# A two-block transformer at fp32 accuracy: GpSimd makes its half of each weight remainder in four instructions of 256 columns instead of one of 1024

### What is the reference?

```python
# first block, each of 2 layers
lat = lat + 0.5 * ml[2] * _swiglu(_modulate(lat, norm_ffn1_g[l], ml[0], ml[1]), *ffn1)
out_lat, _, _ = _token_mixer(_modulate(lat, norm_mix_g[l], ml[3], ml[4]), *mix_w, s_f, s_b)
lat = lat + 0.5 * ml[8] * _swiglu(_modulate(lat, norm_ffn2_g[l], ml[6], ml[7]), *ffn2)
# second block, each of 2 layers
proj = h @ w_in_even[i]            # or w_in_odd
x = x + y                          # y: retention and window attention, or axial attention
x = x + jnp.square(jax.nn.relu(h @ w_mlp_up[layer])) @ w_mlp_down[layer]
```

### What was edited?

The one `tensor_tensor` of POOL over blocks 4 to 7 becomes a loop of four, one for each block, of 256 columns. The semaphore is raised by the last of them only, so what TensorE and SP wait for has the same meaning as before. The wait in front is unchanged too, and stands before the first of the four.

```diff
             def split_lo(slot, j):
                 pool.wait_ge(hi_ready, slot * 2 + 2)
-                pool.tensor_tensor(WL[:, j, 4:8, :], RAW[:, j, 4:8, :], WH[:, j, 4:8, :].bitcast(F32), ALU.subtract)\
-                    .then_inc(lo_ready[1], 1)
+                for kb in range(4, KB):
+                    ins = pool.tensor_tensor(WL[:, j, kb, :], RAW[:, j, kb, :], WH[:, j, kb, :].bitcast(F32), ALU.subtract)
+                ins.then_inc(lo_ready[1], 1)
```

### What does the profiler show before the change?

How to read it: one execution, slowest core, us unless ns; L and a number is a source line. 1 busy time by engine, 2 the same in 40 slices (tenths; PEclk the granted TensorE clock), 3 DMA queues, 4 the chain that set the end, 5 groups by cost and what they waited for, 6 DMA issues and landing times. The chain is left out here.

```text
span 2780.7 us, 43733 instructions
## 1 busy us (share of the span) xinstructions
PE 2652.1 (95%) x17305; PEld 2349.3 (84%) x17305; DVE 1202.7 (43%) x1774; ACT 1093.0 (39%) x1515; POOL 690.5 (25%) x276
## 2 busy tenths in 40 slices
PE   6999998999999999999999999889999999996999
PEld 3788777988888888888878888879999999995999
DVE  3222224237652222252222248654447566634644
ACT  2322233534334222243222246535674544443433
POOL 0222221220012222212222213113433334440443
PEclk8999999999999999999999999899999999997999
DMA  6343362330024333433333434124554344540454
GB/s 235 136 169 130 129 164 106 137 131 7 31 78 158 136 133 130 144 116 130 133 135 136 150 115 154 75 100 151 182 181 145 129 164 178 184 171 31 167 182 152
DMA packets 58502, 376.47 MB, mean 135 GB/s; under 512 B 6223, under 2 KB 12007, under 8 KB 14216
## 3 DMA queue, kind: packets, MB, share of 16 engines
q1 hardware_dynamic: 56988, 371.51, 37.3%
q10 hardware_dynamic: 1388, 3.16, 0.7%
HBM read 370.44 MB, written 3.16 MB: 134 GB/s over the span
## 5 line engine op out<-in xcount | busy, mean ns | idle before, releaser
L1645 POOL TENSOR_TENSOR WL<-RAW,WH 128x1024 fp32r<-128x1024 f32 x272 | 690.3, 2538 | 2077.3 <-ACT WH L1196 2077.3
L1196 ACT ACTIVATE WH<-RAW 128x1024 fp32r<-128x1024 f32 x544 | 545.6, 1050 | 983.6 <-PE PSA L549 980.7
L1668 DVE TENSOR_TENSOR WL<-RAW,WH 128x1024 fp32r<-128x1024 f32 x272 | 348.4, 1281 | 1148.9 <-ACT WH L1196 1148.6
L547 PE MATMUL PSA<-HH,WH 128*128 128x512 f32 (+1 forms) x1664 | 601.0, 361 | 16.5 <-DVE HL L1799 8.6
L548 PE MATMUL PSA<-HL,WH 128*128 128x512 f32 (+1 forms) x1664 | 591.7, 356 | 0.0
L549 PE MATMUL PSA<-HH,WL 128*128 128x512 f32 (+1 forms) x1664 | 590.8, 355 | 0.0
L547 PE MATMUL PSA<-GH,WH 128*128 128x256 f32 (+1 forms) x1640 | 525.2, 320 | 8.7 <-DVE GL L1686 8.4
L548 PE MATMUL PSA<-GL,WH 128*128 128x256 f32 (+1 forms) x1640 | 517.0, 315 | 0.0
L549 PE MATMUL PSA<-GH,WL 128*128 128x256 f32 (+1 forms) x1640 | 516.7, 315 | 0.0
L547 PEld LDWEIGHTS PSA<-HH,WH 128*128 128x128 f32 x1664 | 318.7, 192 | 76.2 <-issue 32.6
L549 PEld LDWEIGHTS PSA<-HH,WL 128*128 128x128 f32 x1664 | 318.7, 192 | 43.7
(11 more groups left out here) (298 smaller groups left out, 3052.3 us busy)
## 6 DMA issues: line engine op xcount, KB each, us to landing
RAW<-in_weights SPq DMA_DIRECT2D x272, 1024.0 KB, 4.8
ADA<-in_w_ada SPq DMA_DIRECT2D x65, 1024.0 KB, 4.8
Zada<-in_w_ada SPq DMA_DIRECT2D x7, 1024.0 KB, 13.3
scratch_bias<-BREL ACTq DMA_DIRECT2D x1, 2048.0 KB
SUMS<-in_c_sums SPq DMA_DIRECT2D x1, 1664.0 KB, 8.3
TB<-scratch_bias SPq DMA_DIRECT2D x1, 1536.0 KB, 10.7
X<-in_x SPq DMA_DIRECT2D x1, 1024.0 KB, 8.3
X<-in_ctx SPq DMA_DIRECT2D x1, 1024.0 KB, 12.4
```

Of the source, the lines that this page charges most:

```text
L547: pe.matmul(out, a_hi, b_hi, start=start, stop=False)
L1196: act.activation(WH[:, j, 4 * h:4 * h + 4, :], RAW[:, j, 4 * h:4 * h + 4, :], ACT.Copy)\
L1645: pool.tensor_tensor(WL[:, j, 4:8, :], RAW[:, j, 4:8, :], WH[:, j, 4:8, :].bitcast(F32), ALU.subtract)\
L1668: dve.tensor_tensor(WL[:, j, 0:4, :], RAW[:, j, 0:4, :], WH[:, j, 0:4, :].bitcast(F32), ALU.subtract)\
```

### What were the times without the change?

| what | value |
|---|---|
| median of 3 runs | 2785.16 us (2783.75 to 2788.25) |
| the profiled execution: its own time | 2782.51 us |
| its span, first to last instruction | 2780.7 us |
| busy in the span: PE / PEld / DVE / ACT / POOL | 2652.1 / 2349.3 / 1202.7 / 1093.0 / 690.5 us |
| POOL's instructions on the remainder | 272, 2538 ns each in the mean |
| granted TensorE clock, mean | 0.976 |

### Faster or slower?

Run time stayed within half a per cent, down by 0.39%.

The changed kernel takes 2773.72 us (median of 7 runs, 2771.53 to 2777.55) against 2785.16 us (7 runs, 2783.75 to 2788.44): ratio 0.9961, 95% interval 0.9951 to 0.9971. The forecast was 2775.4 us, 0.35% faster. In the profiled executions the span went from 2780.7 to 2769.8 us.

A forecast was written before the change was run, and what follows sets the result against it. TensorE was taken as the bound (2652 of 2781 us busy), leaving 129 us of standing to win. Gains of 2.7 + 1.0 + 1.8 + 1.5 + 1.4 + 1.4 = 9.8 us took the median 2785.2 to 2775.4 us; range 2767 to 2791.

The forecast's parts named there:

- The norms: Four norms by stream (457 us and three alike): second `HL` ends at 460.6 instead of 461.28, 0.67 us each, 2.7 together.
- `GLO`: DVE line 2227 at 1762.63 us, held 1.7 of 2.12 us while TensorE waits 3.4; 1.0 us gain left.
- `w_in`: Second layer, from 1705 us: 2.5 us gain from shorter holds, 2.5 us loss from POOL's turns, nothing in sum.
- The rival of pieces that hold together: DVE sees POOL's four pieces as one 2.7 us block; 4.9 us more, 2790.1; chance 20%.
- The price of a piece: POOL on 256 columns takes 0.68 us, four take 2.7 us, 0.35 us more than the one instruction.
- Lateness costs nothing: In `mlp_up` POOL ends at most 1.6 us later, within the 1.95 us of cover before ACT needs the reload.
- `GL` in front of `down`: `GL` at the start of three `down` phases, held 1.1 us each; gain 0.8 + 0.5 + 0.5 = 1.8 us.
- `Z`: DVE's remainder at 2092.53 us, held 2.2 of 3.43 us; TensorE waits 1.5 us for line 2015 behind it; gain 1.5 us.
- `SBS`: DVE line 2058 at 2159.14 us, held 2.2 us in front of line 2060, for which TensorE waits 1.5; gain 1.4 us.
- `GL` at 2251: Four `GL` steps in 6.89 us, two held 2.2 us; TensorE waits 1.5 us for the first; gain 1.4 us.
- Line 1926: Sign in the next profile: this DVE step near 0.6 us means turns taken, above 1.2 us in the mean pieces holding together.
- The rival of starvation: POOL's last piece comes late at `w_in` and `in_even`, TensorE waits; half of 9.8 us lost, about 2780; chance 20%.

The follow-up runs named there:

- e4_rest: Against the kernel before: four pieces in 257 slots, one instruction in eleven slots where TensorE stands and in slots 127 to 130; 2784.3 us, ratio 0.9997.
- e7: Against the kernel before: four pieces everywhere, but two of 512 columns in slots 127 to 130 of the second layer's `w_in`; 2774.14 us, ratio 0.9964.
- e5: Against the kernel before: four pieces everywhere, but one instruction of 1024 columns in slots 127 to 130 of `w_in`; 2775.98 us, ratio 0.9968.
- e3: Against the kernel before: four pieces only in eleven of 272 slots, where TensorE stands, one instruction in all others; 2778.35 us, ratio 0.9975.
- e6: Against the kernel before: the one instruction kept, its semaphore delayed by four tiny POOL instructions of 4 columns in every slot; 2788.78 us, ratio 1.0012.

### Why was the prediction right, point by point?

The total was close (2775.4 against 2773.7), and the mechanism is the one it named. That the total came so close is in part luck: the terms of the sum were not all right, and they made up for each other. The sizes of the changed kernel's steps are from the ledger, partly at more points than are printed. The norms and `GLO` brought 3.2 us less than said, `w_in` 2.9 us more and the other four terms 1.5 us more. Outside the named places 0.5 us were won in front of 430 us, which the change does not explain, and 0.8 lost between 2500 and 2700, where TensorE spent 3.4 us more at 1.2 GHz than before.

- **POOL gives turns at the end of each piece, and takes them.** Right. The rival of pieces that hold together falls with the 0.65 us of the first `HL`; the Trainium skill's rule that consecutive Pool instructions are no barrier (GPSIMD Engine Reference, section 2.1) does not keep the port from DVE here: the trace has DVE's step between two pieces.
- **The price of a piece: 0.68 us predicted.** Right: the least hindered one in the trace is 0.72 us, and four with the start under DVE's remainder take 2.92 where one took 2.49. Without the 0.14 us by which that one was over the unhindered 2.35, that is 2.78, 0.70 a piece from start to start. The Trainium skill's 4497 ns over 2048 columns (GPSIMD Engine Reference, section 3.1) gave an estimate of 0.74; the trace lies between the two, a little nearer to the first.
- **Lateness costs nothing.** Right for the cover: in `mlp_up` four pieces take 3.28 us and SP issues at 2625.77; with 4.8 us to land, ACT's start at 2631.70 leaves 1.1 us where it left 1.95. The rows of the changed kernel for POOL, SP's queue and ACT:

```profile
2622.27 3.28 POOL L1646 TENSOR_TENSOR WL<-RAW,WH 128x256 fp32r<-128x256 f32 x4 [2.56 <-ACT WH L1196]
...
2625.77 0.34 SPq L452 DMA_DIRECT2D RAW<-in_weights  x1
...
2631.70 2.01 ACT L1196 ACTIVATE WH<-RAW 128x1024 fp32r<-128x1024 f32 x2 [0.51 <-PE PSA L549]
```

- **The norms: 2.7 us predicted, 1.1 measured.** Mis-sized. At 457 us the second `HL` is done at 459.84, 0.9 us earlier than before once the 0.5 us by which this kernel is already ahead are taken off; I had 0.67. The ledger has the same 0.9 at all four norms, 3.6 in all, but 2.5 of them are given back within 30 us. What I left out is what TensorE makes of it: it stands less, and then runs a part of the following work at 1.2 GHz. At the third norm this turns the sign, +0.4 us; the changed kernel and the one before, 30 us from there:

```profile
1204.00:1234.00 30.00, 25.94 (x182) 24.88 (x181) 22.68 (x42) 14.51 (x27) 6.17 (x8) 0.89 0.20 71
```

```profile
1205.00:1235.00 30.00, 25.67 (x183) 23.93 (x182) 23.95 (x42) 15.06 (x27) 4.94 (x2) 0.94 0.20 71
```

- **`GLO` in front of the mixer: 1.0 predicted, 0.6 lost.** The wait fell by 2.0 us, and the ledger shows these 2.0 at 1768; by 1845 us they and 0.6 more are given back. Two things stand there: the next wait, for `KE` line 2249, is 1 us longer (4.3 against 3.3), and the matmuls at 1825 to 1840 ran at 1.2 GHz.
- **`GL` in front of `down`: 1.8 predicted, 2.4 measured. `Z`: 1.5 and 1.5. `SBS`: 1.4 and 1.5. `GL` at 2251: 1.4 and 2.2.** Right or a little small; the last one doesn't need its own slot in pieces (`e4_rest`).
- **`w_in`: gain and loss of 2.5 each, so nothing; measured 2.9 gained by 1762 us.** The step that failed is the balance of the two. POOL was as late as said: slot 128's last piece ends at 1722.00, and TensorE has waited 2.4 us for it, from 1719.7. In the waits the loss is 3.2 us, a little over what I took. But the 4.6 us for `ROWS`, of which I had counted 2.5, are gone whole, since a slot in which TensorE waits for the one it no longer waits for the other. That is 1.4 us; two pieces in these slots (e7) show the exchange, and one instruction (e5) brings the wait for `ROWS` back. The other 1.5 us go with the clock: TensorE spent 6.8 us of this stretch at 1.2 GHz before and 3.4 now, and was busy for less time with as many matmuls. The stretch before, then in the changed kernel (columns as above):

```profile
1700.00:1765.00 65.00, 60.40 (x496) 57.70 (x495) 47.73 (x32) 40.60 (x49) 23.18 (x8) 0.95 0.45 163
```

```profile
1698.00:1761.00 63.00, 59.29 (x499) 56.53 (x498) 42.59 (x36) 42.16 (x52) 40.81 (x32) 0.97 0.49 172
```

- **Line 1926.** I gave "near 0.6 us" as the sign of turns and "above 1.2" as the sign of pieces that hold together. It is 0.94 with turns taken: both of its two steps wait for a piece, since POOL takes its turn between them (1.87 us for the two, which were 2.29). The sign was badly put; the first `HL` was the good one.
- **The rival of starvation.** It exists (3.2 us of waits), costs little with four pieces and is the largest single loss with eight (10.2 us of waits for POOL between 1650 and 1760 us).
- **The rival of pieces that hold together** was given three quarters of its chance over 0.2% slower, though its own price, 2790.1 us, is 0.18% slower. The sum and the range do not rest on that; the chance of "slower" was put too high by it.

### What carries over to other kernels?

Where two engines exclude each other for whole instructions, the length of an instruction on the engine with time to spare is a cost on the other one. Look for the few steps of the busy chain that start just behind it and for which the bounding engine stands: eleven of 272 here gave nearly two thirds of the gain, four in `w_in` perhaps the rest, and the other 257 nothing that the time shows. Cut so that a piece ends soon after those steps arrive, and no finer: each cut lets one more instruction of the other engine in front, and where those are long (2.3 us here) eight pieces lost what four had won, the larger part of it where POOL was starved. When differences are below 0.3%, lay the traces beside each other matmul by matmul, and look at the granted clock before a cause is given to a loss.

### What did the runs show of the hardware that was not expected?

- The clock's share. The profiled executions spend between 132 us (before) and 152 us (e3) of their span at 1.2 GHz, most of it in stretches during or behind waits of TensorE at the start, the norms, the mixers and the attention. Some come and go between kernels that have the same work there: at 735 to 765 us the mean granted clock is 1.00 before and 0.89 in e6, with POOL idle in both. TensorE's idle time alone orders the kernels more evenly than the span: 128.6 us before, 116.7 changed, 119.4 in e3, 125.7 in e4, 129.2 in e6. The runs of the changed kernel spread over 6 us, those of the kernel before over 4.7. What decides whether such a stretch comes was not tested.
- DVE waiting for POOL and POOL waiting for DVE both show as busy time. In `w_in` nine pieces fill 20.4 us of POOL's row for 6.3 us of work (9 x 0.70).
- A POOL instruction with two inputs in SBUF takes, where nothing hinders it, 0.19 us for 4 columns (e6), 0.72 for 256 and 2.34 for 1024: the shortest of each in the traces.
